# Expert pages loaded by kind instead of by half, a second set of down pages in both layers, and layer two's raw S5 matrices staged in DRAM

## The chip, the cores and the metric

One core of a Trainium2 chip runs the whole program. The metric is the device time of one execution in microseconds, the median of the runs shown. The engines named below are PE (matrix products), ACT (activations and copies out of PSUM), DVE (vector work), POOL and SP; SP does nothing here but issue transfers from DRAM into on-chip memory, in program order, and wait for semaphores between them. POOL issues a few small transfers through its own queue.

## What is computed

The reference is a two-layer encoder on 256 tokens of width 1024, all in float32. Each layer has four token mixers side by side (a short gated convolution, a bidirectional S5 recurrence, multi-head latent attention, a Hyena convolution by Fourier transforms), a merge, cross-attention to 256 memory tokens, and a mixture of 32 experts:

```python
x = x + merged @ w_mix_out[l]
x = x + cross_attention(rmsnorm(x, xa_norm[l]), mem_n, xa_w_q[l], xa_w_kv[l], xa_w_o[l])
x = x + hier_moe(rmsnorm(x, moe_norm[l]), ..., moe_w_gate[l], moe_w_up[l], moe_w_down[l])
# hier_moe, per expert e (each token goes to 2 of the 32):
hid = silu(t @ w_gate[e]) * (t @ w_up[e])      # 1024 -> 256, twice
out = out + (hid * combine[e]) @ w_down[e]     # 256 -> 1024
```

An expert's gate, up and down matrices are 1 MB each, so the experts of one layer are 100.7 MB of weights, read once per layer.

## The kernel before

**The experts.** The 32 experts are worked on in eight groups of four (`QUADS = 8`, numbered 0 to 7 below, `q` in the code). Tokens are gathered into 32 slots per expert. For one group PE makes, in this order: the first half of the gate and up products (`gate_up`, line 2081, first four of eight k tiles), the second half, the gather of the next group's tokens (line 2071), the transposes of the hidden values (2088), the scatter of the group before (2106), and the down product (`come_down`, 2099). ACT takes the silu of the gate product (line 938), DVE multiplies it with the up product (`expert_value`, line 1566), and ACT copies gathered tokens (930).

**The pages.** A group's gate and up weights fill two pages of 4.19 MB each, `gates` and `wide`. Each page holds one half of the k tiles of both matrices: a row of a transfer is 4 KB long (four k tiles of 256 columns of one expert and one partition), and two transfers (gate, up) fill a page. The down weights fill a page of four ring slots, in rows of 8 KB; the last group's are loaded in two column halves, rows of 4 KB. In layer one (`l = 0`) there is one down page (`first_page`, ring slots 0 to 3), so a group's down weights are asked for when the group before has made its down product. In layer two (`l = 1`) there is a second one (`other_page`: ring slots 4 and 5, `memT`, the normalized memory, and `both_dft`, the Fourier tables), since memory and tables are no longer needed there. It is filled for group 1 before the expert stage begins.

**SP's order in the expert stage.** For q = 1 to 7: wait for the first-half product of group q-1, load page one of group q; wait for the second-half product, load page two; wait for a down product, load a down page. At the end of layer one SP goes on with the weights of layer two (`w_in` chunks, ring slots 5, 1, 2, 3, 0), of which the first may start early and the others wait for the last down product.

**The S5 matrices.** The raw B and C matrices of a layer lie in DRAM in an order that makes rows of 64 and 256 bytes. SP loads them into ring slot 4: for layer one at the start (lines 494 and 499), for layer two when cross-attention of layer one has made its last product. DVE builds the block matrices from them (`s5_b_blocks`, `s5_c_blocks`, lines 1075 to 1091) at the end of layer one's expert stage, after the first-half product of group 7 and ahead of that group's `expert_value` in its program.

**The other lines that follow.** The first products of a layer are line 1666 (`project`), those of the S5 recurrence 1719 and 1732.

Of the kernel before, what the change touches and what calls it, by code (L numbers as in the profile page):

```python
# [23 lines left out]
P = 128  # L24
# [63 lines left out]
MORE_PE, MORE_ACT, MORE_DVE, MORE_LOADS = 1 + 6 * QUADS, 4 + 6 * QUADS, 1 + QUADS, 8 * QUADS  # L88
# [8 lines left out]
SLOT_OF = [5, 1, 2, 3, 0] + [(1, 2, 3, 5, 0)[i % 5] if i < len(IN_ORDER) else SLOTS_OF[CHUNKS[i][0]][CHUNKS[i][1]]  # L97
# [125 lines left out]
def encoder(nc, a, out):  # L223

    with ExitStack() as ctx:
# [62 lines left out]
        decay = view(both_dft, SLOT - TT * W, TT, W)  # L288
# [36 lines left out]
        b_raw = view(ring[:, S5_SLOT, :], 0, 2, ALL_TILES, 16)  # L325
        c_raw = view(ring[:, S5_SLOT, :], 1024, 2, 2 * WT, 64)
# [60 lines left out]
        gu_page = tuple(view(b, 0, QUAD, 2, KT // 2, FF) for b in (gates, wide))  # L387
# [20 lines left out]
        gu_loaded = [signal(f"expert_gate_up_{h}_loaded", 2 * QUADS, 16) for h in ("low", "high")]  # L408
# [8 lines left out]
        half_turned = semaphore("half_turned")  # L417
        cleared, set_up, angle_step = semaphore("cleared"), semaphore("constants_set"), semaphore("angle_step")
# [19 lines left out]
        moe_low, moe_gu = signal("expert_low_half_product", QUADS), signal("expert_gate_up_product", QUADS)  # L438
# [52 lines left out]
        def load_s5_b(eng, l):  # L491

            for ri, w in enumerate(("s5_b_re", "s5_b_im")):
                eng.dma_start(b_raw[:, ri, :, :], a[w][l].rearrange("d (t g) p h -> (g p) (d t) h", g=2)).then_inc(s5_b_loaded[l], 16)

        def load_s5_c(eng, l):

            for ri, w in enumerate(("s5_c_re", "s5_c_im")):
                eng.dma_start(c_raw[:, ri, :, :], a[w][l].rearrange("d (j q) h p -> (q h) (d j) p", q=8)).then_inc(s5_c_loaded[l], 16)


        def gate_up_of(w, l, q, h):

            half = slice(h * (KT // 2 * FF), (h + 1) * (KT // 2 * FF))
            return a[w][l][QUAD * q:QUAD * (q + 1)].rearrange("e (p k) c -> p e (k c)", p=P)[:, :, half]
# [6 lines left out]
        def _(sp):  # L512
# [37 lines left out]
            def gate_up(l, q, h):  # L550

                for j, w in enumerate(("moe_w_gate", "moe_w_up")):
                    sp.dma_start(gu_page[h][:, :, j].rearrange("p e k c -> p e (k c)"), gate_up_of(w, l, q, h)).then_inc(*gu_loaded[h].rise())

            def down(l, q, half=slice(0, SLOT), signal=None):

                for e in range(QUAD):
                    sp.dma_start(down_page(l, q)[e][:, half], down_of(l, QUAD * q + e)[:, half]).then_inc(signal or down_loaded[l][q % 2], 16)
# [5 lines left out]
            for l in range(DEPTH):  # L564
                begin_layer(*gu_loaded)
                for i, chunk in enumerate(CHUNKS):
# [4 lines left out]
                    elif l and SLOT_OF[i] == 5:  # L571
                        sp.wait_ge(*done(l - 1, LAST_USE[("xa_o", 1)]))
                    elif l:
                        sp.wait_ge(*moe_down(l - 1, QUADS))
                        sp.wait_ge(*more_over(l - 1, 1))
                    load(l, i)
                    if l == 0 and i == 0:
                        sp.wait_ge(cleared, 1)
                        load_small(sp, 0)
                    if l == 0 and i == 1:  # L580
                        load_s5_b(sp, 0)
                        load_s5_c(sp, 0)
# [38 lines left out]
        def _(g):  # L621
# [18 lines left out]
            for l in range(DEPTH):  # L640
                begin_layer(route_loaded)
                g.wait_ge(*vec["h"](l, KT))
                for dst, src in ((filter_w[0:HY_EMB, 0, :], a["hy_f_w1"][l]), (filter_w[:, 1, :], a["hy_f_w2"][l]),
# [5 lines left out]
                    g.dma_start(dst, src).then_inc(*route_loaded.rise())  # L649


        @block.scalar
        def _(sc):
# [80 lines left out]
            for l in range(DEPTH):  # L734
# [201 lines left out]
                for q in range(QUADS):  # L936
                    sc.wait_ge(*moe_gu(l, q + 1))
                    sc.activation(silu, psum[:, q % 2, 0:FF], ACT.Silu).then_inc(*act["silu"].rise())  # L938
# [8 lines left out]
                    sc.activation(hidT, psum[:, (q + 1) % 2, 0:FF].rearrange("p (a b) -> p a b", a=2),  # L947
                                  ACT.Identity).then_inc(*act["hidT"].rise())
                    if q == 4 and l + 1 < DEPTH:
                        s5_columns(l + 1, psum[:, (q + 1) % 2, FF:FF + P])  # L950
# [10 lines left out]
                with sc.Else():  # L961
                    with sc.Fori(0, MORE) as t:
# [7 lines left out]
                        for q in range(QUADS):  # L970
                            def half_of(h):

                                for j, w in enumerate(("moe_w_gate", "moe_w_up")):
                                    sc.dma_start(gu_page[1][:, :, j].rearrange("p e k c -> p e (k c)"), gate_up_of(w, l, q, h)).then_inc(more_loaded.sem, 16)

                            half_of(0)
                            for e in range(QUAD):
                                sc.dma_start(first_page[e], down_of(l, QUAD * q + e)).then_inc(more_loaded.sem, 16)
# [5 lines left out]
                            half_of(1)  # L984
# [1298 lines left out]
```

## Time and profile before

| | us |
|---|---|
| median of 3 runs (1521.1 to 1522.28) | 1522.16 |
| the profiled execution | 1520.09 |
| its span, first to last instruction | 1518.3 |
| PE busy | 1361.7 |
| DVE busy | 742.7 |
| ACT busy | 468.0 |
| on the chain that ended last: PE 68%, DMA 22% of the span | |

A profile is one execution. Its page gives the busy time of each engine, the span in 40 equal slices of 38 us, the transfers, and the chain of work that ended last, followed back from the end. PE is busy for 90% of the span, but a chain through PE is not bound by PE everywhere: in two stretches, the expert stages, the chain runs through a transfer.

### The profile page before, as it was taken

The numbers are of one execution on the slowest core, as the hardware profiler recorded it, in microseconds if no ns is written. First come the engines' busy times: TensorE is split into PE (matmuls) and PEld (weight loads), VectorE is DVE, ScalarE is ACT, GpSimd is POOL, SyncE is SP. The second block draws the span as 40 slices with busy tenths as digits, with TensorE's granted clock in tenths as the row PEclk, the third lists the DMA queues.
The fourth block names the chain that finished last, engine by engine and source line by source line (L and its number), as shares of the span: only waits on it lengthen the run. The fifth ranks groups of instructions, "written<-read, shape, count | busy, mean of one in ns | idle before, by whom it ended". The sixth has DMA issues, their size and how long they took to land.

```text
span 1518.3 us, 19293 instructions
## 1 busy us (share of the span) xinstructions
PE 1361.7 (90%) x7891; PEld 1016.0 (67%) x7891; DVE 742.7 (49%) x1394; ACT 468.0 (31%) x932; POOL 25.2 (2%) x48
## 2 busy tenths in 40 slices
PE   7999999999999977765799999999999998767677
PEld 6788888867889743432378888888678897433344
DVE  6797978569721420200229968784796225000002
ACT  3632676352101310200035346762520022100011
POOL 5000000000000000000010000000000000000000
PEclk9999999999999988898799999999999999998789
DMA  9444443521374469999955454545204924999995
GB/s 248 153 118 139 139 139 114 153 91 67 112 270 173 139 254 413 413 412 414 410 163 158 118 156 122 139 132 151 86 28 155 336 88 197 375 412 412 415 407 222
DMA packets 191163, 328.12 MB, mean 216 GB/s; under 512 B 48709, under 2 KB 135315, under 8 KB 183774
## 3 DMA queue, kind: packets, MB, share of 16 engines
q1 hardware_dynamic: 189022, 324.68, 60.9%
q0 software_dynamic: 1472, 1.57, 0.5%
q8 instruction: 66, 1.08, 0.3%
q10 hardware_dynamic: 576, 0.57, 0.1%
q14 instruction: 27, 0.22, 0.0%
HBM read 325.75 MB, written 1.05 MB: 215 GB/s over the span
## 4 chain that ended last, share of the span: by engine, by line
PE 68%; DMA 22%; DVE 6%; ACT 2%; issue 1%; SPq 0%; ACTq 0%; DVEq 0%
PE psum L1666 43%; DMA wide<-in_moe_w_up 21%; PE psum L2081 6%; PE psum L1732 2%; PE psum L2025 2%; PE psum L1927 2%; PE psum L1892 1%; PE psum L1755 1%; PE psum L1908 1%; PE psum L1719 1%; PE psum L1959 1%; PE psum L2106 1%; PE psum L1684 1%; PE psum L1766 1%; PE psum L1779 1%
## 5 line engine op out<-in xcount | busy, mean ns | idle before, releaser
L1666 PE MATMUL psum<-hT,ring 128*128 128x256 f32 x2464 | 542.2, 380 | 1.3 <-DVE hT L1144 1.3
L1666 PEld LDWEIGHTS psum<-hT,ring 128*128 128x128 f32 x2464 | 463.4, 189 | 76.6 <-issue 13.3
L2081 PE MATMUL psum<-wide,arena 128*32 128x512 f32 x512 | 86.7, 839 | 75.7 <-DMA wide<-in_moe_w_up 75.7
L1566 DVE TENSOR_TENSOR arena<-arena,psum 128x256 f32<-128x256 f32 x16 | 9.8, 610 | 240.2 <-ACT arena L938 240.2
L2081 PEld LDWEIGHTS psum<-wide,arena 128*32 128x32 f32 x512 | 19.7, 146 | 142.1 <-DMA wide<-in_moe_w_up 88.6
L1666 PE MATMUL psum<-wide,ring 128*128 128x256 f32 x512 | 113.2, 380 | 0.0
L657 ACT ACTIVATE arena<-psum 128x512 f32<-128x512 f32 (+2 forms) x76 | 41.2, 553 | 221.1 <-PE psum L1666 165.9
L1666 PEld LDWEIGHTS psum<-wide,ring 128*128 128x128 f32 x512 | 96.5, 190 | 14.2 <-issue 1.6
L2081 PE MATMUL psum<-gates,arena 128*32 128x512 f32 x512 | 68.4, 682 | 40.1 <-DMA gates<-in_moe_w_up 38.8
L1580 DVE COPY rope_t<-psum 128x512 f32<-128x512 f32 x16 | 11.1, 692 | 153.9 <-PE psum L2099 153.9
L938 ACT ACTIVATE arena<-psum 128x256 f32<-128x256 f32 x16 | 6.1, 384 | 251.9 <-PE psum L2081 251.9
L1265 DVE TENSOR_TENSOR_SCAN arena<-s_col,arena 128x256 f32<-128x256 f32 x128 | 81.1, 675 | 0.1
L2081 PEld LDWEIGHTS psum<-gates,arena 128*32 128x32 f32 x512 | 20.2, 122 | 86.3 <-issue 84.4
L2071 PEld LDWEIGHTS psum<-arena 128*128 128x128 f32 x512 | 62.3, 203 | 12.4 <-issue 12.4
L2071 PE MATMUL psum<-arena 128*128 128x128 f32 x512 | 65.1, 289 | 2.0 <-DVE arena L1538 2.0
L2106 PE MATMUL psum<-arena,rope_t 128*128 128x256 f32 x256 | 58.0, 380 | 1.8 <-DVE rope_t L1580 1.8
L2099 PE MATMUL psum<-ring,arena 128*32 128x512 f32 x448 | 58.2, 595 | 1.5 <-ACT arena L947 1.5
L657 ACT ACT_TABLE_LOAD x46 | 59.0, 1283 | 1.4 <-PE psum L1755 0.6
L1248 DVE TENSOR_TENSOR arena<-psum,arena 128x512 f32<-128x512 f32 x64 | 44.1, 690 | 28.8 <-PE psum L1719 15.5
L1666 PE MATMUL psum<-arena,ring 128*128 128x256 f32 x256 | 56.4, 380 | 0.0
L1666 PEld LDWEIGHTS psum<-arena,ring 128*128 128x128 f32 x256 | 48.5, 190 | 8.1 <-issue 1.7
L2106 PEld LDWEIGHTS psum<-arena,rope_t 128*128 128x128 f32 x256 | 47.4, 190 | 9.4 <-ACT rope_t L952 3.6
(359 smaller groups left out, 1771.7 us busy)
## 6 DMA issues: line engine op xcount, KB each, us to landing
ring<-in_w_in SPq DMA_DIRECT2D x64, 1024.0 KB, 5.8
ring<-in_moe_w_down SPq DMA_DIRECT2D x50, 1024.0 KB, 17.6
gates<-in_moe_w_gate SPq DMA_DIRECT2D x16, 2048.0 KB, 19.8
gates<-in_moe_w_up SPq DMA_DIRECT2D x16, 2048.0 KB, 24.5
wide<-in_moe_w_gate SPq DMA_DIRECT2D x16, 2048.0 KB, 19.2
wide<-in_moe_w_up SPq DMA_DIRECT2D x16, 2048.0 KB, 23.9
ring<-in_s_w_glu SPq DMA_DIRECT2D x8, 1024.0 KB, 5.0
ring<-in_w_mix_out SPq DMA_DIRECT2D x8, 1024.0 KB, 5.2
```

Of the source, the lines that this page charges most:

```text
L657: sc.activation(dst, src, func, **kw).then_inc(*sig.rise())
L1248: step(v.tensor_tensor(prod[:, 0], bu, cos, ALU.mult))
L1265: step(v.tensor_tensor_scan(prod[:, 1, ri], decays, prod[:, 0, ri], 0.0, ALU.mult, ALU.add))
L1666: ins = pe.matmul(out, w[:, k, c0:c0 + m], rhs[:, k, :], start=k == 0, stop=k == nk - 1)
L1684: ins = pe.matmul(b[:, 0:T], ones[:], squares[:, k, :], start=k == 0, stop=k == KT - 1)
L1732: ins = pe.matmul(psum[rows, 4, 0:T], cT[:, ri * 2 * WT + d * WT + j, rows], of[q][:, ri, :], start=n == 0, stop=n == 3)
L1927: finish(pe.matmul(b, table, (of_sin if i // 2 else of_cos)[:, i % 2, :], start=True, stop=True))
L2025: ins = pe.matmul(b[:, h * XD:(h + 1) * XD], memT[:, k, t * P:(t + 1) * P], w[:, k, XD:], start=k == 0, stop=k == KT - 1)
L2071: ins = pe.matmul(psum[:, 2 + k // 4, (k % 4) * P:(k % 4 + 1) * P], h_tok[:, t, k, :], pick[:, t, QUAD * q:QUAD * (q + 1), :].rearrange("p ...
L2081: ins = pe.matmul(psum[rows, b, :].rearrange("p (a c) -> p a c", a=2), hg[:, h * (KT // 2) + k, rows], gu_page[page][:, e, :, k, :], start ...
L2099: ins = pe.matmul(psum[rows, 2 + i, :], hidT[:, f, rows], page[e][:, f * D + i * 512:f * D + (i + 1) * 512], start=f == 0, stop=f == 1)
L2106: ins = pe.matmul(psum[:, 4 + m // 2, (m % 2) * T:(m % 2 + 1) * T], y_row[:, m * P:(m + 1) * P], back[:, q, :], start=first and m % 2 == 0 ...
```

## The change

- A page holds one kind: `gates` all eight k tiles of the gate matrices of four experts, `wide` the same of the up matrices. One transfer of 4.19 MB fills a page, in rows of 8 KB. PE makes the gate product, then the up product, each of 8 k tiles in pieces of 256 columns instead of 4 k tiles in pieces of 512. The gate product lies in PSUM bank 0 and the up product in bank 1 for every group. ACT's silu waits for the gate product alone, DVE's `expert_value` for the silu and the up product.
- Both layers use the two down pages. POOL copies the normalized memory and the tables into a DRAM tensor `kept` during layer one; SP waits for that (`saved`) before it fills `other_page`, and loads both back after the fifth weight chunk of layer two. The users of memory and tables in layer two wait for that.
- POOL copies layer two's raw S5 matrices into `kept[2]`, laid out by partitions, during layer one. SP loads them from there in two transfers with rows of 4 KB, into columns of `arena`, ahead of the up page of group 7 of layer one. Since these columns held the slot selections, SP waits for the gather of group 7 (`moe_hg`) first.
- Chunks of layer two in ring slots 0 to 3 wait for the down product of group 6; only the fifth, in slot 5, waits for the last one. The order of the first five slots is 0, 1, 2, 3, 5.
- A path for crowded experts, which is not taken with these inputs, is adapted too.

```diff
+        kept = nc.dram_tensor("kept", (3, P, SLOT), F32, kind="Internal").ap()
-        def down_page(l, q):
-            return other_page if l == DEPTH - 1 and q % 2 else first_page
+        def down_page(q):
+            return other_page if q % 2 else first_page
...
+        s5_raw = [arena[:, 2048:2048 + SLOT] if l else ring[:, S5_SLOT, :] for l in range(DEPTH)]
...
-        gu_page = tuple(view(b, 0, QUAD, 2, KT // 2, FF) for b in (gates, wide))
+        gu_page = tuple(view(b, 0, QUAD, KT, FF) for b in (gates, wide))
...
             def gate_up(l, q, h):
-                for j, w in enumerate(("moe_w_gate", "moe_w_up")):
-                    sp.dma_start(gu_page[h][:, :, j].rearrange("p e k c -> p e (k c)"), gate_up_of(w, l, q, h)).then_inc(*gu_loaded[h].rise())
+                sp.dma_start(gu_page[h].rearrange("p e k c -> p e (k c)"), gate_up_of(h, l, q)).then_inc(*gu_loaded[h].rise())
...
-                    elif l and SLOT_OF[i] == 5:
-                        sp.wait_ge(*done(l - 1, LAST_USE[("xa_o", 1)]))
+                    elif l and SLOT_OF[i] < 4:
+                        sp.wait_ge(*moe_down(l - 1, QUADS - 1))
...
+                    if l and chunk == ("in_h", 2):
+                        sp.dma_start(tables, kept[1][:, 0:6 * P + TT * W]).then_inc(tables_back, 16)
+                        sp.dma_start(memT[:].rearrange("p k t -> p (k t)"), kept[0]).then_inc(mem_back, 16)
...
                 sp.wait_ge(*done(l, ("xa_o", 3)))
-                if l + 1 < DEPTH:
-                    load_s5_b(sp, l + 1)
-                    load_s5_c(sp, l + 1)
-                else:
-                    down(l, 1)
+                if l == 0:
+                    sp.wait_ge(saved, 6 * 16)
+                down(l, 1)
                 for q in range(1, QUADS):
-                    sp.wait_ge(*moe_low(l, q))
+                    sp.wait_ge(*moe_gate(l, q))
                     gate_up(l, q, 0)
-                    sp.wait_ge(*moe_gu(l, q))
+                    sp.wait_ge(*moe_up(l, q))
+                    if q == QUADS - 1 and l + 1 < DEPTH:
+                        sp.wait_ge(*moe_hg(l, 2 * QUADS))
+                        for half, loaded in ((0, s5_b_loaded), (1, s5_c_loaded)):
+                            cols = slice(1024 * half, 1024 * (half + 1))
+                            sp.dma_start(s5_raw[l + 1][:, cols], kept[2][:, cols]).then_inc(loaded[l + 1], 16)
                     gate_up(l, q, 1)
                     if q == QUADS - 1:
-                        sp.wait_ge(*moe_down(l, q - 1 if l + 1 == DEPTH else q))
+                        sp.wait_ge(*moe_down(l, q - 1))
                         down(l, q, slice(0, D))
                         down(l, q, slice(D, 2 * D), last_down_loaded[l])
-                    elif l + 1 < DEPTH:
-                        sp.wait_ge(*moe_down(l, q))
-                        down(l, q)
                     elif q < QUADS - 2:
                         sp.wait_ge(*moe_down(l, q))
                         down(l, q + 1)
... (POOL, after its small loads of a layer)
+                if l == 0:
+                    load_s5_b(g, 1, view(kept[2], 0, 2, ALL_TILES, 16), saved)
+                    load_s5_c(g, 1, view(kept[2], 1024, 2, 2 * WT, 64), saved)
+                    g.wait_ge(mem_scaled, KT)
+                    g.dma_start(kept[0], memT[:].rearrange("p k t -> p (k t)")).then_inc(saved, 16)
+                    g.wait_ge(angle_step, 11)
+                    g.dma_start(kept[1][:, 0:6 * P + TT * W], tables).then_inc(saved, 16)
... (ACT)
-                    sc.wait_ge(*moe_gu(l, q + 1))
-                    sc.activation(silu, psum[:, q % 2, 0:FF], ACT.Silu).then_inc(*act["silu"].rise())
+                    sc.wait_ge(*moe_gate(l, q + 1))
+                    sc.activation(silu, psum[:, 0, 0:FF], ACT.Silu).then_inc(*act["silu"].rise())
... (DVE)
                     if last:
-                        v.wait_ge(*moe_low(l, QUADS))
+                        v.wait_ge(*moe_gate(l, QUADS))
                         ready_link(v.memset(b_blk, 0.0))
                         s5_b_blocks(l + 1)
                         s5_c_blocks(l + 1)
                     v.wait_ge(*act["silu"](l, q + 1))
-                    result("hid", expert_value(q % 2), settle=False)
+                    v.wait_ge(*moe_up(l, q + 1))
+                    result("hid", expert_value(), settle=False)
... (PE)
-                def gate_up(b, h, page):
-                    for k in range(KT // 2):
+                def gate_up(b, page):
+                    for k in range(KT):
                         for e in range(QUAD):
                             rows = slice(SLOTS * e, SLOTS * (e + 1))
-                            ins = pe.matmul(psum[rows, b, :].rearrange("p (a c) -> p a c", a=2), hg[:, h * (KT // 2) + k, rows],
-                                            gu_page[page][:, e, :, k, :], start=h == 0 and k == 0, stop=h == 1 and k == KT // 2 - 1)
+                            ins = pe.matmul(psum[rows, b, 0:FF], hg[:, k, rows], gu_page[page][:, e, k, :], start=k == 0, stop=k == KT - 1)
```

## Rows read from the trace of the kernel before

**Rows 1.** The page's slices of 38 us: share of the transfer engines, GB/s.

```profile
DMA  9444443521374469999955454545204924999995
GB/s 248 153 118 139 139 139 114 153 91 67 112 270 173 139 254 413 413 412 414 410 163 158 118 156 122 139 132 151 86 28 155 336 88 197 375 412 412 415 407 222
```

**Rows 2.** Chain that ended last, in order: start us, us, work; experts, one S5 product.

```profile
720.84 6.41 PE psum L2081 x32
727.68 23.58 DMA wide<-in_moe_w_up
751.30 6.54 PE psum L2081 x32
...
767.37 3.69 PE psum L2106 x16
...
825.77 1.86 PE psum L1732 x32
...
1469.00 6.09 PE psum L2081 x32
...
1489.75 3.69 PE psum L2081 x32
...
1502.90 3.69 PE psum L2106 x16
```

**Rows 3.** Windows: length, busy PE PEld DVE ACT POOL, granted clock, DMA share, GB/s.

```profile
1252.00:1260.00 8.00, 7.91 (x40) 6.79 (x41) 3.35 (x13) 4.13 (x9) 0.00 (x0) 1.00 1.01 426
1316.00:1324.00 8.00, 7.02 (x48) 2.98 (x49) 0.61 (x1) 0.38 (x1) 0.00 (x0) 0.73 1.01 421
577.00:594.00 17.00, 13.33 (x93) 6.57 (x91) 0.69 (x1) 1.47 (x3) 0.00 (x0) 0.90 1.02 408
...
752.00:760.00 8.00, 6.78 (x38) 2.08 (x31) 3.38 (x7) 0.77 (x2) 0.00 (x0) 0.68 1.03 404
```

**Rows 4.** Timeline, SP's issues in layer one: start us, us, instruction.

```profile
520.78 0.38 SPq L494 DMA_DIRECT2D ring<-in_s_b_re  x1
...
544.25 0.37 SPq L553 DMA_DIRECT2D gates<-in_moe_w_gate  x1
```

**Rows 5.** Windows: early in layer one, SP's S5 loads, the stream's start.

```profile
44.00:48.00 4.00, 4.00 (x20) 3.54 (x19) 2.95 (x7) 3.80 (x12) 0.00 (x0) 1.00 0.01 4
...
524.00:528.00 4.00, 3.40 (x31) 3.06 (x28) 2.40 (x12) 1.64 (x3) 0.00 (x0) 1.00 0.84 94
...
544.00:548.00 4.00, 4.00 (x40) 1.36 (x33) 0.00 (x0) 0.31 (x1) 0.00 (x0) 1.00 0.65 186
```

**Rows 6.** Timeline, PE at the end of layer two's expert groups.

```profile
1474.97 3.84 PE L2071 MATMUL psum<-arena 128*128 128x128 f32 x32
...
1485.87 3.62 PE L2081 MATMUL psum<-gates,arena 128*32 128x512 f32 x32
...
1499.89 0.11 PEld L2099 LDWEIGHTS psum<-ring,arena 128*32 128x32 f32 x2 [0.53 <-DMA both_dft<-in_moe_w_down]
```

**Rows 7.** Timeline, layer one: group 2's second half; DVE at group 7.

```profile
599.23 5.72 PE L2081 MATMUL psum<-wide,arena 128*32 128x512 f32 x32 [4.84 <-DMA wide<-in_moe_w_up]
...
745.32 1.76 DVE L1574 MEMSET gates<- 128x2048 f32 x1 [6.35 <-PE psum L2081]
...
752.90 2.06 DVE L1091 TENSOR_SCALAR gates<-ring,small 128x512 f32<-128x512 f32 x4
...
758.35 0.60 DVE L1566 TENSOR_TENSOR arena<-arena,psum 128x256 f32<-128x256 f32 x1 [3.39 <-ACT arena L938]
```

**Rows 8.** Timeline, layer one: POOL's last small load, PE's third weight chunk.

```profile
29.76 0.55 POOL L649 DMA_DIRECT2D bias<-in_moe_b_expert  x1
...
42.59 7.17 PE L1666 MATMUL psum<-hT,ring 128*128 128x256 f32 x32
```

**Rows 9.** Transfer issues: tensors, queue, count, KB each, median us to landing.

```profile
ring<-in_s_b_re SPq DMA_DIRECT2D x2, 256.0 KB, 7.6
...
route_w<-in_moe_w_expert POOLq DMA_DIRECT2D x2, 128.0 KB, 4.2
```

More of the change, by code:

```diff
@@ L323, in encoder @@
         ys = u_fwd
-        b_raw = view(ring[:, S5_SLOT, :], 0, 2, ALL_TILES, 16)
-        c_raw = view(ring[:, S5_SLOT, :], 1024, 2, 2 * WT, 64)
+        s5_raw = [arena[:, 2048:2048 + SLOT] if l else ring[:, S5_SLOT, :] for l in range(DEPTH)]
+        b_raw = [view(raw, 0, 2, ALL_TILES, 16) for raw in s5_raw]
+        c_raw = [view(raw, 1024, 2, 2 * WT, 64) for raw in s5_raw]
         b_blk = view(gates, 1024, 2, ALL_TILES, 2, 16)
@@ L407, in encoder @@
         slot_loaded = [semaphore(f"slot{s}_loaded") for s in range(RING)]
-        gu_loaded = [signal(f"expert_gate_up_{h}_loaded", 2 * QUADS, 16) for h in ("low", "high")]
+        gu_loaded = [signal(f"expert_{w}_loaded", QUADS, 16) for w in ("gate", "up")]
         down_loaded = [[semaphore(f"expert_down{l}_{n}_loaded") for n in ("even", "odd")] for l in range(DEPTH)]
@@ L489, in load_s5_par, with load_s5_b, load_s5_c, gate_up_of @@
                 eng.dma_start(s5_all[:, l, c:c + n], w).then_inc(s5_par_loaded[l], 16)
-        def load_s5_b(eng, l):
+        def load_s5_b(eng, l, dst, signal):
             for ri, w in enumerate(("s5_b_re", "s5_b_im")):
-                eng.dma_start(b_raw[:, ri, :, :], a[w][l].rearrange("d (t g) p h -> (g p) (d t) h", g=2)).then_inc(s5_b_loaded[l], 16)
-        def load_s5_c(eng, l):
+                eng.dma_start(dst[:, ri, :, :], a[w][l].rearrange("d (t g) p h -> (g p) (d t) h", g=2)).then_inc(signal, 16)
+        def load_s5_c(eng, l, dst, signal):
             for ri, w in enumerate(("s5_c_re", "s5_c_im")):
[L499 to L505, printed above, removed]
+                eng.dma_start(dst[:, ri, :, :], a[w][l].rearrange("d (j q) h p -> (q h) (d j) p", q=8)).then_inc(signal, 16)
+        def gate_up_of(h, l, q):
+            return a[("moe_w_gate", "moe_w_up")[h]][l][QUAD * q:QUAD * (q + 1)].rearrange("e (p k) c -> p e (k c)", p=P)
         def down_of(l, e):
@@ L970, in _, with load_page @@
                         for q in range(QUADS):
[L971 to L976, printed above, removed]
+                            def load_page(h):
+                                sc.dma_start(gu_page[1].rearrange("p e k c -> p e (k c)"), gate_up_of(h, l, q)).then_inc(more_loaded.sem, 16)
+                            load_page(0)
                             for e in range(QUAD):
-                                sc.dma_start(first_page[e], down_of(l, QUAD * q + e)).then_inc(more_loaded.sem, 16)
+                                sc.dma_start(other_page[e], down_of(l, QUAD * q + e)).then_inc(more_loaded.sem, 16)
                             sc.wait_ge(*more_pe(l, t * MORE_PE + (2 + 6 * q)))
@@ L1086, in s5_c_blocks @@
             def s5_c_blocks(l):
-                v.wait_ge(s5_c_loaded[l], 2 * 16)
+                v.wait_ge(s5_c_loaded[l], 16 if l else 2 * 16)
                 for ri in range(2):
                     for g in range(2):
-                        ins = v.tensor_scalar(c_blk[:, ri, :, g, :], c_raw[:, ri], half[g], 1.0 - 2.0 * ri, ALU.mult, ALU.mult)
+                        ins = v.tensor_scalar(c_blk[:, ri, :, g, :], c_raw[l][:, ri], half[g], 1.0 - 2.0 * ri, ALU.mult, ALU.mult)
                         if ri == 1 and g == 1:
@@ L1370, in attention @@
                             between(h)
+                if l:
+                    v.wait_ge(tables_back, 16)
                 def decayed(o, i):
@@ L1637, in _ @@
             for l in range(DEPTH):
-                begin_layer(product, s5_bu, s5_y, moe_hg, moe_low, moe_gu, moe_turn, moe_down, moe_back, moe_out)
+                begin_layer(product, s5_bu, s5_y, moe_hg, moe_gate, moe_up, moe_turn, moe_down, moe_back, moe_out)
                 def begin(job):
@@ L1923, in transform @@
                         pe.wait_ge(angle_step, 11)
+                    else:
+                        pe.wait_ge(tables_back, 16)
                     for i in range(4):
@@ L2009, in xa_keys @@
                     finish(ins)
-                pe.wait_ge(mem_scaled, KT)
+                if l == 0:
+                    pe.wait_ge(mem_scaled, KT)
+                else:
+                    pe.wait_ge(mem_back, 16)
                 xa_keys(0)
@@ L2164, in landed @@
                         return down_loaded[l][q % 2], 16 * QUAD * (q // 2 + 1)
-                    come_down(down_page(l, q), landed).then_inc(*moe_down.rise())
+                    come_down(down_page(q), landed).then_inc(*moe_down.rise())
                 pe.wait_ge(*act["y"](l, QUADS))
@@ L2225, in encoder @@
                 raise AssertionError(f"{sig.sem} rises {sig.count} times, not {DEPTH * sig.per_layer}")
-        for sig in [product, vector_step, route_loaded, moe_hg, moe_low, moe_gu, moe_turn, moe_down, moe_back, moe_out,
+        for sig in [product, vector_step, route_loaded, moe_hg, moe_gate, moe_up, moe_turn, moe_down, moe_back, moe_out,
                     *gu_loaded, s5_bu, s5_y, *act.values(), *vec.values()]:
```

65 lines of the change are left out of this document (34 added, 31 removed).

## The prediction, made before the change was run

> **What bounds the kernel now.** I read the page's slices first [rows 1]. Twice, for some 200 us, the transfer engines are busy for over 90% and move 407 to 415 GB/s: slices 15 to 19 and 35 to 38, counted from 0. These are the expert stages; elsewhere the engines are less than two thirds busy on the whole. The chain of waits says the same from PE's side [rows 2]: in each group of four experts PE waits some 23.6 us for the second page and then works about 6.4 us on it, and the landings come every 30.46 us (720.84 to 751.30). A group is 12.58 MB; over 30.46 us that is 413 GB/s. So inside an expert stage time is bytes over rate, and PE matters only after the last pages.
>
> Call u the landing of group 6's second page, 720.84 in layer one and 1469.00 in layer two [rows 2]. The last scatter begins 46.53 us after u in layer one (767.37), 33.90 in layer two (1502.90). This is the gap between the two forms of the down pages that the trace already holds: up to u both layers have moved six page pairs and five down pages; after u layer one still moves down 6, the pair of group 7 and down 7, layer two only the pair and down 7.
>
> The rate is read by window [rows 3]. Down pages, in rows of 8 KB, move at 426 and 421 GB/s; gate and up pages, in rows of 4 KB, at 408. The last down page, the same tensor in rows of 4 KB, moves at 404. So length of row, not tensor or place, separates them.
>
> **Part one: pages by kind, rows of 8 KB.** I take 423 GB/s for them, nearest to the down rows inside the stream (421), and 409 for the old ones. A pair of 8.39 MB then takes 19.83 us instead of 20.51, so six pairs up to u bring 4.1 us in each layer. Bounds: 0 (rate stays) to 5.2 (427).
>
> The Trainium skill, "DMA: Bandwidth & Descriptors", section "Bandwidth" (Why small descriptors are slow), puts a fixed cost of about 3 cycles on each packet besides one cycle for every 32 bytes. An estimate by that page: 8 KB as one packet takes 259 cycles, as two 262, so the pairs would gain 1.2% and not 3.4%, and the sum below would come to about 1513. The trace differs: 404 against 426 GB/s for one tensor [rows 3].
>
> PE makes each product in 64 pieces of 256 columns instead of 32 of 512. The S5 product at line 1732 has this shape (quarter-width weights, 256 columns) and needs 1.86 us for 32 pieces [rows 2], so 3.72 us for 64; the old half takes 3.62 [rows 6]. Cost 0.1 us, once where it delays the first request of a stage and once at its end; elsewhere transfers hide it.
>
> The silu moves off the end of each group: it starts after the gate product. From the end of the second product to the start of DVE's product is 0.5 us now (757.84 in [rows 2], 758.35 in [rows 7]). Inside the stage transfers hide this; at the ends it counts.
>
> **Part two: layer one with two down pages.** The 4.19 MB of down page 1 move ahead of the stage. They are asked for where the S5 loads stand now, at 520.78 [rows 4]; at 423 GB/s they take 9.9 us and are through by 533, while the stage's first request goes out at 544.25 [rows 4]: hidden, with 11 us to spare. The S5 loads that leave this place were hidden too and bring nothing.
>
> Layer one after u, in us from u:
> - +6.1: the second product of group 6 ends; it takes 6.09 [rows 2]. Now SP must also wait for the gather of group 7: it ends 3.84 us after 1474.97 [rows 6], at +9.8.
> - From request to flow takes 1.95 us: asked at 544.25, and the window to 548 holds 1.8 us of full flow [rows 4, 5]. The S5 bytes flow from +11.8. The gate page of group 7, asked for before u, ends its flow near +8.8 (a page's 9.9 after u, less about 1.1 from last byte to landing; that delay bounded by 0 and 1.95). So the engines stand idle for some 3 us (2 to 4): a wait that the change brings. The up page and down page 7 are queued behind it on SP.
> - S5 matrices, 1.05 MB in rows of 4 KB: 2.6 us, to +14.4. Up page: 9.9, to +24.3, seen at +25.4.
> - PE has made the gate product by +20.6: the analogous half ends at 1489.49 [rows 6]. After some 5 us of idleness the up product begins at 1.2 GHz (the clock granted in a window with such a landing is 0.73 of the full 2.4 [rows 3]); the nearest row, after 4.84 us, took 5.72 [rows 7]. It ends at +31.1.
> - DVE builds the S5 blocks after the gate product: 0.5 us later the first, and 9.64 us from 745.32 to the last one's end at 754.96 [rows 7]. So +30.8; the cover is 0.3 us. A faster up page would gain only that, a later gate product costs one for one.
> - From DVE's product to the last scatter: 767.37 - 758.35 = 9.02 [rows 2, 7]. Down page 7 has landed at about +36, before its product's second half. The last scatter begins at +40.2.
>
> So 46.5 - 40.2 = 6.3 us, bounds 5 to 6.7. With part one and the late first request layer one gains 6.3 + 4.1 - 0.1 = 10.3 us.
>
> **Layer two after u.** No S5 load, no gather wait. The up page now lands at about +19.9, before the gate product ends at +20.6; the up product ends at +24.3, the last scatter begins 9.1 us later, at +33.4. Before, the down product's second half had waited 0.53 us for its page, at +30.9 [rows 6]; that page's rows stay at 4 KB, but the stream ahead is a pair shorter. So 0.5 us, and 4.1 + 0.5 - 0.1 = 4.5.
>
> **What moves elsewhere, at nothing.** Weight chunks of layer two: four may now land before the last scatter; now too they are there when PE takes them up, so no wait is there to remove. Memory and tables come back (1.97 MB, under 6 us) behind the fifth chunk; the next chunk is asked for when the second is used up, 14 us into the layer. Banks, slot order and the path not taken change no wait on the chain.
>
> POOL's copies start after 30.3 us [rows 8] beside the first weight chunks. The same pieces from SP fill the engines for about 8 us (63, 84 and 52% of three windows, the middle one in [rows 5]). The engines are empty at 44 to 48 [rows 5], so chunks asked for early could land 8 us later at the worst; PE takes the third at 42.59 [rows 8] and the later ones from 50 on. I take 0, bound 2.4: the third chunk is the first of three queued ones and so lands well before 44. Below nothing is excluded: nothing leaves that stretch.
>
> **Sum.** 10.3 + 4.5 = 14.8 us off the profiled execution: 1520.09 - 14.8 = 1505.3 (its span was 1518.3). The median stands 2.07 above that execution, so 1522.16 - 14.8 = 1507.4.
>
> **Rivals.**
> 1. The row length brings nothing (the change doesn't do what it says): pages by kind move at 409 because one transfer serves four experts. For it: no such transfer is in the trace. Against: the same tensor at two row lengths [rows 3]. Only the reorder is left: layer one 5.9, layer two nothing, as its last down page then binds as before. 1516.3. Half the effect, as by the page's rule, gives 1512 to 1513.
> 2. Slower: SP stands at the wait for POOL's copies. In layer one it is ahead of down page 1 and so of the stage's first request. If they end at s, the stream starts at s + 2 and carries down page 1 as well (9.9 us): cost s - 534 once s passes 534. The gain is gone at s = 549, and at 552 the time is 1525. That needs 520 us for 10240 pieces of 64 and 256 bytes. For: no copy from DRAM to DRAM is in the trace. Against: such loads landed 7.6 us after issue from SP, and POOL's 1024 pieces of 128 bytes 4.2 us [rows 9]; ten times that is 42.
> 3. The idle 3 us in layer one don't come, or the up product is warm: DVE's blocks then bind, 0.3 us better, 1507. It changes nothing that can be measured.
>
> **How the numbers follow.** Forecast 0.75, with its own bounds: rate 420 to 427 moves the sum by +1.8 to -2.2, layer one's end by +1.3 to -0.3, the early chunks by up to 2.4. Rival 1 has 0.1 in full and 0.06 in part, rival 2 has 0.04; 0.05 is for what the trace doesn't show. The range, 1503 to 1515, takes in the forecast's bounds and the partial rate, not the full rivals. A measurement of this kernel tells some 0.2% (3 us) from no change. Faster by more than that: forecast and both forms of rival 1, 0.92; within: 0.04; slower: rival 2, 0.04.
>
> **What would show it.** Windows inside an expert stage at 421 GB/s or more, landings 29.7 us apart; layer one with a short drop of the transfers after its last gather, then its last scatter 40 us after u; layer two 33.4 after u. If the windows stay at 410, part one is wrong; if the first page request of layer one comes later than 24 us after cross-attention's last product, rival 2 holds; if PE waits for ring chunks before 60 us, the early cover is gone.

## The result, and the profile after

The changed kernel takes 1515.40 us (median of 6 runs, 1512.01 to 1517.35) beside 1522.22 for the kernel before (6 runs): a ratio of 0.9955, 95% interval 0.9939 to 0.9971. Run once more on another occasion it gave 1516.04 beside 1521.48, ratio 0.9949 (0.9931 to 0.9967). The change gains 7 us, half of the 14.8 that were predicted, and 1515.40 lies just above the predicted range.

The page of the changed kernel (slices of 38 us; queue: packets, MB, share) answers to [rows 1]:

```profile
GB/s 241 183 126 150 179 125 130 147 84 84 106 257 195 166 270 421 421 421 415 370 209 150 119 156 124 139 133 143 95 28 145 337 84 215 365 421 421 420 412 217
...
q8 instruction: 74, 1.21, 0.3%
```

The stages move 421 GB/s where they moved 410 to 415. The second line is new to this reading: instructions, too, come through the transfer engines. Queue q8 has 74 packets of 16 KB (66 before); a second instruction queue has 27 in both kernels. The 8 more packets go with 2048 more instructions of PE: 8915 products and as many weight loads, 7891 of each before.

The chain of the changed kernel (start us, us, work) answers to [rows 2]:

```profile
659.11 5.39 PE psum L2104 x64
...
688.93 6.06 PE psum L2104 x64
695.00 25.09 DMA wide<-in_moe_w_up
720.13 5.76 PE psum L2104 x64
...
730.60 14.85 DMA wide<-in_moe_w_up
745.50 5.09 PE psum L2104 x64
...
759.73 3.69 PE psum L2128 x16
763.42 3.41 issue
766.83 1.97 PE psum L1718 x16
...
775.29 14.06 PE psum L1684 x64
...
1400.74 5.15 PE psum L2104 x64
...
1432.00 6.57 PE psum L2104 x64
...
1461.82 5.33 PE psum L2104 x64
...
1495.07 3.69 PE psum L2128 x16
```

L2104 is the gate or up product, L2128 the scatter, L1718 a transpose at the start of layer two's work, L1684 its first projection (1666 before). Three things are to be seen. One: second pages land 29.8 us apart (659.11 to 688.93), but once in each layer 31.2 or 31.3 (688.93 to 720.13, and 1400.74 to 1432.00). Two: layer one's last scatter begins 39.60 us after u (46.53 before), layer two's 33.25 (33.90). Three: behind that scatter PE stands for 3.41 us for nothing that the chain names. In the chain before, layer two's first work follows its scatter (767.37, [rows 2]) so:

```profile
771.38 1.97 PE psum L1700 x16
...
779.83 14.07 PE psum L1666 x64
```

By stretches of the profiled executions, with the second profile of the changed kernel beside the first (differences from the kernel before, us):

| stretch | before | predicted | after | after, again |
|---|---|---|---|---|
| start to first projection | 24.52 | 0 | +1.5 | +1.4 |
| layer one, to the stage's first request | 519.73 | 0 | 0.0 | 0.0 |
| request to u, layer one | 176.59 | -4.0 | -2.2 | -2.3 |
| u to last scatter, layer one | 46.53 | -6.3 | -6.9 | -4.4 |
| last scatter to layer two's first projection | 12.46 | 0 | **+3.1** | **+4.5** |
| layer two, to the stage's first request | 512.37 | 0 | -0.3 | -0.8 |
| request to u, layer two | 176.80 | -4.0 | -2.3 | -2.7 |
| u to last scatter, layer two | 33.90 | -0.5 | -0.7 | -0.4 |
| last scatter to the end | 15.40 | 0 | +0.3 | +0.9 |
| sum (spans 1518.3, 1510.8, 1514.5) | | -14.8 | -7.5 | -3.8 |

The windows of the changed kernel (length, busy PE PEld DVE ACT POOL, granted clock, DMA share, GB/s) show where to look:

```profile
577.00:594.00 17.00, 13.17 (x135) 8.49 (x133) 0.69 (x1) 2.45 (x5) 0.00 (x0) 1.00 1.01 422
728.00:732.00 4.00, 4.00 (x28) 3.74 (x28) 0.00 (x0) 1.38 (x3) 0.00 (x0) 1.00 0.40 96
...
764.00:768.00 4.00, 1.17 (x11) 1.17 (x12) 0.15 (x1) 2.14 (x4) 0.00 (x0) 1.00 1.10 351
```

The first is the window that moved 408 GB/s in [rows 3]. The second is the drop that SP's new wait was to bring. In the third, just where PE stands idle, the transfer engines are full: they carry the weight chunks of layer two, which the change asks for early. In the kernel before, the window in which its last scatter begins was empty:

```profile
764.00:768.00 4.00, 3.09 (x27) 1.13 (x20) 0.69 (x1) 0.60 (x1) 0.00 (x0) 1.00 0.01 2
```

DVE at group 7 in the timeline of the changed kernel, beside [rows 7]: the memset, and the product of silu and up, for which DVE, done with the S5 blocks, now waits only 0.19 us for PE:

```profile
740.89 1.76 DVE L1591 MEMSET gates<- 128x2048 f32 x1 [3.22 <-PE psum L2104]
...
750.71 0.60 DVE L1583 TENSOR_TENSOR arena<-arena,psum 128x256 f32<-128x256 f32 x1 [0.19 <-PE psum L2104]
```

### The profile page after: what moved, and what is told of

Its sections match the earlier page's. It is cut to its first block, busy times and chain, and to the rows that moved or that the text cites. A ratio compares the mean times of both kernels' runs of the same rounds, so it can differ in the third digit from the quotient of the medians.

```text
span 1510.8 us, 21329 instructions
## 1 busy us (share of the span) xinstructions
PE 1358.6 (90%) x8915; PEld 1056.4 (70%) x8915; DVE 744.3 (49%) x1394; ACT 467.9 (31%) x932; POOL 31.7 (2%) x54
## 4 chain that ended last, share of the span: by engine, by line
PE 68%; DMA 21%; DVE 7%; ACT 2%; issue 1%; SPq 1%; ACTq 0%; DVEq 0%
PE psum L1684 43%; DMA wide<-in_moe_w_up 21%; PE psum L2104 6%; PE psum L1750 2%; PE psum L2048 2%; PE psum L1947 2%; PE psum L1910 1%; PE psum L1773 1%; PE psum L1926 1%; PE psum L2094 1%; PE psum L1737 1%; PE psum L1979 1%; PE psum L2128 1%; PE psum L1784 1%; PE psum L1797 1%
## 5 line engine op out<-in xcount | busy, mean ns | idle before, releaser
L1684 PE MATMUL psum<-hT,ring 128*128 128x256 f32 x2464 | 542.2, 380 | 1.3 <-DVE hT L1158 1.3
L1684 PEld LDWEIGHTS psum<-hT,ring 128*128 128x128 f32 x2464 | 463.4, 189 | 76.6 <-issue 13.3
L2104 PE MATMUL psum<-wide,arena 128*32 128x256 f32 x1024 | 84.9, 504 | 73.1 <-DMA wide<-in_moe_w_up 73.1
L2104 PEld LDWEIGHTS psum<-wide,arena 128*32 128x32 f32 x1024 | 39.8, 144 | 117.8 <-DMA wide<-in_moe_w_up 79.8
L1684 PE MATMUL psum<-wide,ring 128*128 128x256 f32 x512 | 113.2, 380 | 0.0
L1684 PEld LDWEIGHTS psum<-wide,ring 128*128 128x128 f32 x512 | 96.5, 190 | 14.2 <-issue 1.6
L2104 PE MATMUL psum<-gates,arena 128*32 128x256 f32 x1024 | 67.0, 420 | 34.5 <-DMA gates<-in_moe_w_gate 33.2
L2104 PEld LDWEIGHTS psum<-gates,arena 128*32 128x32 f32 x1024 | 41.3, 120 | 65.3 <-issue 50.7
L945 ACT ACTIVATE arena<-psum 128x512 f32<-128x512 f32 x32 | 19.1, 597 | 188.3 <-PE psum L2094 188.3
L2128 PE MATMUL psum<-arena,rope_t 128*128 128x256 f32 x256 | 58.0, 380 | 1.8 <-DVE rope_t L1598 1.8
L1684 PE MATMUL psum<-arena,ring 128*128 128x256 f32 x256 | 56.4, 380 | 0.0
L1684 PEld LDWEIGHTS psum<-arena,ring 128*128 128x128 f32 x256 | 48.5, 190 | 8.1 <-issue 1.7
L2128 PEld LDWEIGHTS psum<-arena,rope_t 128*128 128x128 f32 x256 | 47.4, 190 | 9.3 <-ACT rope_t L967 3.6
```

The source lines that it names most:

```text
L945: sc.activation(hg[:, 4 * i:4 * i + 4, :], psum[:, 2 + i, :].rearrange("p (k s) -> p k s", k=4), ACT.Identity).then_inc(*act["hg"].rise())
L1684: ins = pe.matmul(out, w[:, k, c0:c0 + m], rhs[:, k, :], start=k == 0, stop=k == nk - 1)
L2104: ins = pe.matmul(psum[rows, b, 0:FF], hg[:, k, rows], gu_page[page][:, e, k, :], start=k == 0, stop=k == KT - 1)
L2128: ins = pe.matmul(psum[:, 4 + m // 2, (m % 2) * T:(m % 2 + 1) * T], y_row[:, m * P:(m + 1) * P], back[:, q, :], start=first and m % 2 == 0 ...
```

## The experiments

### The layer boundary

Behind the last scatter PE branches around the path for crowded experts. **Theory A:** the instructions behind the branch come through the transfer engines and stand behind the queued chunk rows. **Rival B:** something else in the new order costs the 3 us. Two runs tell them apart. `late_chunks` lets only the first chunk go early:

```diff
-                    elif l and SLOT_OF[i] < 4:
+                    elif l and SLOT_OF[i] == 0:
                         sp.wait_ge(*moe_down(l - 1, QUADS - 1))
```

> Only the first weight chunk of layer two is still asked for early; the next three wait, as in the kernel before, until PE has passed the branch around the crowded path. In the changed kernel 15.56 us lie between layer one's last scatter and layer two's first projection, 3.1 more than before (12.46), and in them PE stands 3.41 us for nothing that the chain shows while four chunks are in flight. Theory A: after its branch PE fetches its instructions through the transfer engines, and the fetch stands behind the queued chunk rows. Then the gap goes, the stretch is 12.2 to 12.8 us, and the kernel is 2.5 to 3.3 us faster than the changed one (median about 1512.4). Rival B: the 3 us come from elsewhere in the new order (the tables, the sums on DVE): the stretch stays at 15 to 16 us and the time does not change. Rival C: A holds, but the late chunks are then missed by the first projections (fourth chunk landing later than PE wants it), and the gain is given back within 40 us.

`no_branch` keeps the early chunks:

```diff
-                with pe.If(flag < 1):
-                    pe.sem_inc(more_pe.sem, MORE * MORE_PE)
-                    pe.sem_inc(more_over.sem, 1)
-                with pe.Else():
...
+                pe.sem_inc(more_pe.sem, MORE * MORE_PE)
+                pe.sem_inc(more_over.sem, 1)
```

(and the same on ACT and DVE; the loads of `flag` and the crowded path go with the branch)

> The changed kernel with its chunks early, but without the crowded path and the branch around it on PE, ACT and DVE (that path, which these inputs do not take, is left out). Theory A (the fetch after a taken branch stands behind the chunk rows): the 3.41 us gap of PE goes although the chunks are in flight, last scatter to first projection 12.2 to 12.8 us. Rival B (something else in the new order): the stretch stays at 15 to 16 us. If the transfers in flight slow every fetch, branch or not: between 13 and 15.

The chain of the run with late chunks:

```profile
764.22 3.69 PE psum L2128 x16
768.81 1.97 PE psum L1718 x16
...
777.26 14.07 PE psum L1684 x64
```

The chain of the run without the branch (its scatter is L2077, the transpose L1667):

```profile
762.56 3.69 PE psum L2077 x16
766.25 1.75 PE psum L1667 x16
...
774.49 14.07 PE psum L1633 x64
```

With late chunks the gap falls from 3.41 to 0.90 us (764.22 + 3.69 to 768.81; the kernel before has 0.32) and the stretch is 13.04; without the branch the gap is gone although the chunks are in flight, and the stretch is 11.93. Each takes away one of the two causes, and either is enough. The packets of q8 in the kept traces show the wait itself. Counted from the start of the last scatter, the packet at the branch begins after 1.5 us in the kernel before, 2.2 with late chunks, and 4.5 and 4.4 in the two profiles of the changed kernel; in all of them PE goes on 2.4 to 2.7 us after the packet's start. Without the branch PE goes on at 766.25, and the next packet comes only at 769.63. So theory A is shown and B falls. C (late chunks missed by the projections) does not occur: from its first projection layer two takes 512.4 us to the stage's first request, 512.37 before. Timed, `late_chunks` has a median of 1513.29 (ratio 0.9934, 0.9913 to 0.9956); the gain over the changed kernel is of the expected sign, but its interval overlaps that kernel's.

### The length of a row

`half_rows` loads each page in two transfers:

```diff
-                sp.dma_start(gu_page[h].rearrange("p e k c -> p e (k c)"), gate_up_of(h, l, q)).then_inc(*gu_loaded[h].rise())
+                for n in range(2):
+                    cols = slice(n * KT // 2 * FF, (n + 1) * KT // 2 * FF)
+                    sp.dma_start(gu_page[h].rearrange("p e k c -> p e (k c)")[:, :, cols], gate_up_of(h, l, q)[:, :, cols]).then_inc(*gu_loaded[h].rise())
```

> The changed kernel, but each page by kind comes in two transfers that have rows of 4 KB again; bytes, order, products and pieces stay. If the row's length sets the rate (step a of the prediction): some 409 GB/s in the stage, landings of second pages 30.4 us apart instead of 29.8, the landing of group 6's second page 177.5 to 178.5 us after the stage's first request instead of 174.3, in both layers, and 8 to 9 us more in all (median about 1523.5, as slow as the kernel before or slower). Rival (one transfer for four experts is the cause, not the row): rate and landings as in the changed kernel, no difference beyond 1 us. A half effect (1.2 per cent on the pairs): 3 us.

The window of this run:

```profile
577.00:594.00 17.00, 13.20 (x120) 8.18 (x122) 0.69 (x1) 1.47 (x3) 0.00 (x0) 0.90 1.03 409
```

Its chain:

```profile
660.02 6.00 PE psum L2106 x64
...
690.42 6.15 PE psum L2106 x64
...
722.24 5.35 PE psum L2106 x64
```

409 GB/s again, landings 30.40 us apart, and the one long period is there too (31.82). From request to u it takes 178.1 us in layer one and 177.9 in layer two, 3.7 and 3.4 more than the changed kernel. The edit also doubles the number of transfers, but that is not the cause: down pages, in transfers of 1 MB with rows of 8 KB, moved 426 and 421 GB/s [rows 3]. The median is 1522.29, ratio to the kernel before 1.0007 (0.9993 to 1.0021). So the net gain is that of the rows; the rest of the change cancels out: in this profile layer one's end gains 5.5 us, and the layer boundary (4.7) and the long periods take it back.

### The one long period

**Theory F:** the instruction packets hold up one transfer engine, and a page has landed only when the last engine is through; the place in the program decides when that shows. The rival is the page itself, its address. In `no_branch`, layer one (with the same instructions up to its stage) has its long period at the same group, layer two, behind the removed branch, one group later (1430.26 to 1461.11, 30.85). `fewer_pieces` and `more_pieces` change the number of PE's instructions:

```diff
-                    for k in range(KT):
+                    for k in range(KT // 2):
...
```

> Gate and up products run over the first half of the contraction only (the second half is left out, so 32 pieces a product instead of 64); pages, requests and the rest stay. In the changed kernel one period between second pages is 31.2 us in each layer, the others 29.8; in layer one it is the one from group 5 to 6, in layer two from group 4 to 5, and without the branch the latter moved to the next group while layer one's stayed. Theory F: PE's instructions come through the same transfer engines (74 packets of that queue, 66 in the kernel before), the place in the program decides which engine they hold up, and the page waits for the engine furthest behind. Then with half the pieces the packets fall to about 66, the long period goes or moves to another group, and at most one is left in a layer; group 6's second page lands 172.8 to 173.2 us after the first request instead of 174.3 if it goes. Rival (the page itself, its address): the long period stays between groups 5 and 6 and between 4 and 5.

```diff
+                    for c in (slice(0, FF // 2), slice(FF // 2, FF)):
...
-                            ins = pe.matmul(psum[rows, b, 0:FF], hg[:, k, rows], gu_page[page][:, e, k, :], start=k == 0, stop=k == KT - 1)
+                                ins = pe.matmul(psum[rows, b, c], hg[:, k, rows], gu_page[page][:, e, k, c], start=k == 0, stop=k == KT - 1)
```

> Gate and up products in 128 pieces of 128 columns instead of 64 of 256; nothing is left out. Theory F (instruction packets hold up the page): the packets rise from 74 to about 90 and each layer shows two or more long periods, or one longer than 31.2, so that group 6's second page lands 175.5 to 178 us after the first request instead of 174.3. Rival (the page's address): one period of 31.2 in the same places, 174.3 as now. The products themselves grow from some 3.7 to 5 to 7.4 us at the full clock, which transfers hide inside the stage and which costs 1.5 to 4 us at each layer's end.

The chain of the run with half the pieces, then that of the run with twice as many:

```profile
657.96 3.69 PE psum L2104 x32
...
687.78 3.68 PE psum L2104 x32
...
717.59 3.62 PE psum L2104 x32
```

```profile
627.36 6.56 PE psum L2105 x128
...
658.69 6.27 PE psum L2105 x128
...
688.51 5.04 PE psum L2105 x128
...
718.27 5.37 PE psum L2105 x128
```

With half the pieces no period in either layer is longer than 30.02 us, u comes 173.1 and 172.8 us after the request (the changed kernel 174.4 and 174.5), and the instruction packets are 66. With twice as many they are 90, and the long period (31.33) moves two groups ahead; but there is still about one in each layer, not two, and u stays at 174.3 and 174.4. So the page's address is out. Both edits also change how long PE's products take, so by themselves they do not single out the packets.

The kept traces do. A transfer ends with sixteen reports on its semaphore, as many as there are transfer engines, and it has landed with the last of them. Here are the reports of the second pages of layer one, with the packets of q8 since the stage's first request:

| second page of group | 1 | 2 | 3 | 4 | 5 | 6 |
|---|---|---|---|---|---|---|
| before: packets so far | 1 | 2 | 3 | 4 | 5 | 6 |
| reports late by 1.5 to 2 us | 1 | 2 | 3 | 4 | 5 | 6 |
| changed: packets so far | 1 | 3 | 5 | 6 | 8 | 10 |
| reports late by 1.5 to 2 us | 1 | 3 | 5 | 6 | 8 | 6 |
| reports late by over 3 us | 0 | 0 | 0 | 0 | 0 | 2 |

Late is counted from the first report of the page. Up to the eighth packet each one makes one more report late; the ninth and tenth make two reports late twice over, and the page waits for these: that is the long period. It comes with the ninth packet in `no_branch` too, in layer two one group later, and in the run with twice as many pieces two groups earlier. There the sixteenth packet has come by u, and eight reports are late by over 3 us, none by more than 3.6: two rounds cost one step. With half the pieces there are seven packets up to u and no step. So theory F is shown. In `best` (below), whose PE program is that of the changed kernel, layer two's step was spread over two periods (30.69 and 30.24): its ninth packet made a report 2.9 us late, the tenth one 3.3.

### The end of layer one

The prediction put DVE's S5 blocks 0.3 us behind the up page, so that the 3 us in which the transfers stand idle would be worth nothing alone. `up_first` asks for the up page first:

```diff
+                        gate_up(l, q, 1)
                         sp.wait_ge(*moe_hg(l, 2 * QUADS))
...
-                    gate_up(l, q, 1)
+                    else:
+                        gate_up(l, q, 1)
```

> The changed kernel, but in layer one SP asks for group 7's up page before it waits for the gather and asks for the S5 matrices; DVE's order stays (S5 blocks, then the product of silu and up). The sum held that the blocks on DVE are only 0.3 us behind the path through the up page, so: the idle 3 us of the transfers go, the up page lands 20 us after u instead of 25.4, but the S5 matrices come some 5 us later too, the blocks end at +31 to +33 us, and the last scatter still begins 39 to 42 us after u (39.6 now). If the idle transfers alone were the bound: 36.5 to 37 us.

Its chain:

```profile
718.62 5.35 PE psum L2106 x64
...
727.76 12.26 DMA arena<-kept
...
748.63 0.61 DVE arena L1585
...
759.59 3.69 PE psum L2130 x16
```

Last scatter at +40.97: no gain. The chain now runs through the S5 load and DVE's blocks, and the product (L1585) waits for them until 748.63, +30.0. That step of the prediction is shown. The one execution took 1510.21 us, and its boundary 13.10 instead of 15.56: PE's packet begins only 2.0 us behind the start of the scatter.

`up_dve` also turns DVE's order round, and `best` adds the late chunks:

```diff
                         ready_link(v.memset(b_blk, 0.0))
-                        s5_b_blocks(l + 1)
-                        s5_c_blocks(l + 1)
...
                     result("hid", expert_value(), settle=False)
+                    if last:
+                        s5_b_blocks(l + 1)
+                        s5_c_blocks(l + 1)
```

> As the run that asked for the up page first, and DVE now multiplies silu and up for group 7 before it builds the S5 blocks (the memset stays ahead). With the up page first alone the last scatter stayed at +41.0 after group 6's second page, as the blocks on DVE end at +30. With both, DVE's product should begin near +25, the blocks (7.9 us) fill DVE's wait for the last down product, and the end is bound by down page 7, which lands near +32.5: last scatter at +34 to +36, 4 to 7 us better than the 39.6 to 42.3 of the runs with the changed kernel's order. If the S5 matrices land later than the product (after +25), the blocks end later than the down product and cost up to 3 us of that. PE's branch then falls again among the queued weight chunks, so its gap (1 to 3.4 us) stays.

> Up page first, DVE's product before the blocks, and three of the four early weight chunks back behind PE's branch. Sum of the single effects on the changed kernel (median 1515.4): layer one's end -4 to -6, the layer boundary -2.5 to -3: 1506.5 to 1509. In the profile: last scatter at +34 to +36, from it to layer two's first projection 12.5 to 13.1 us. If the two overlap (the branch no longer meets any chunk), only the first: about 1510.

The chain of `best`:

```profile
720.14 5.35 PE psum L2107 x64
...
739.86 15.21 DMA both_dft<-in_moe_w_down
755.11 3.62 PE psum L2124 x16
759.65 3.69 PE psum L2131 x16
763.68 1.97 PE psum L1721 x16
...
772.14 14.07 PE psum L1687 x64
```

The last scatter came at +37.7 in `up_dve` (one execution, 1511.53) and +39.5 here, not +34 to +36. The down page's second half is now last; it lands at +35.0, not +32.5. Part of that is a dip of the flow just behind u, in the windows of `best`:

```profile
720.00:724.00 4.00, 3.86 (x44) 2.07 (x48) 0.00 (x0) 0.00 (x0) 0.00 (x0) 0.61 0.98 330
```

PE, idle until the landing, then needs 3.62 us for the 16 pieces of that half, at a granted clock of 0.53 (nearly all at 1.2 GHz); all 32 take 3.62 us in the next chain below (757.58), at 1.00. The boundary is 12.49 us. The time, 1507.46 (ratio 0.9899, 0.9883 to 0.9916), lies in the forecast, but in part by luck: beside the two profiles of the changed kernel (below), the boundary gives 3.1 and 4.4 us instead of 2.5 to 3, layer one's end 0.1 and 2.6 instead of 4 to 6.

The last three runs, on one chip, were to say what is a kernel's and what is one execution's.

> The changed kernel once more, unchanged, beside the two runs below on one chip. Median 1513.5 to 1516.5 as before (1515.4). If the long periods come from the place in the program, they stand again between groups 5 and 6 of layer one and 4 and 5 of layer two (31.1 to 31.4 us). The gap of PE at the layer boundary is again over 3 us, and from group 6's second page to the last scatter of layer one 39.5 to 42.5 us. The first projection begins between 24 and 28 us whatever the kernel, as in the eight runs seen, so the start of the profiled run (26.05 against 24.52 before) says nothing on POOL's copies.

> Up page first and DVE's product before the blocks, chunks early as in the changed kernel. In the single profile the last scatter came 37.8 us after group 6's second page, and the branch met the chunks' end only (gap 1.15 us). Median 1510 to 1513, 2.5 to 5 us better than the changed kernel; if the single profile was a lucky one, 1513 to 1515.

> All three edits together. Median 1506 to 1509 as before, 2 to 5 us better than the run without the late chunks. Layer boundary 12.4 to 13.1 us, layer one's end bound by the landing of down page 7 (34 to 35.5 us after group 6's second page), last scatter at +37 to +40.

The stretches of the kernel before are those of its one profile:

| kernel | median us | ratio to before (95%) | u to last scatter | scatter to projection |
|---|---|---|---|---|
| before | 1521.48 | | 46.53 | 12.46 |
| changed, again | 1516.04 | 0.9949 (0.9931 to 0.9967) | 42.13 | 16.93 |
| `up_dve_timed` | 1511.37 | 0.9932 (0.9916 to 0.9949) | 39.68 | 14.42 |
| `best_again` | 1508.30 | 0.9911 (0.9898 to 0.9924) | 40.04 | 12.38 |

The changed kernel's long periods stood where they were expected (31.05 in layer one, 31.11 in layer two). The chain of its second profile:

```profile
719.92 5.79 PE psum L2104 x64
...
746.91 6.00 PE psum L2104 x64
...
757.58 3.62 PE psum L2121 x32
762.05 3.69 PE psum L2128 x16
765.74 3.37 issue
769.11 3.38 PE psum L1718 x16
```

The gap comes again, and the transposes behind it take 3.38 us at a granted clock of 0.55, instead of 1.97 at 1.00. The three edits of `best` together gain 7.7 us on the changed kernel.

## Why the prediction was wrong, point by point

- **The step that failed is "What moves elsewhere, at nothing"**, in its first sentence: chunks of layer two may land before the last scatter, and nothing is there to lose. That weighed only who waits for the chunks. It did not ask whom they delay: PE's fetch behind the branch. The boundary grew by 3.1 and 4.5 us in the two profiles, where the sum had 0. The Trainium skill, "Runtime: NRT & Kernel Launch", section "Instruction fetch mechanics", says that a taken branch breaks the sequential prefetch, and that a target outside the two blocks held has to be fetched by a transfer before work goes on. The trace agrees: PE goes on 2.4 to 2.7 us after its packet begins, whenever that is, and without the branch it goes on at once, before any packet.
- **Part one: the rate was right, its worth was not.** 422 GB/s and 29.8 us a period were forecast as 423 and 29.7; `half_rows` prices the rows at 3.4 to 3.7 us a layer, the sum had 4.1. But 2.2 to 2.7 came, as one period of each stage grew by 1.3 to 1.5 us with the pieces that the pages by kind need. The prediction counted these pieces as 0.1 us of PE and left out that they are instructions, which the transfer engines carry: a second step that failed. Rival 1 falls: the two row lengths differ by 3.2% here (422 to 409). The estimate of 1.2% by the Trainium skill, "DMA: Bandwidth & Descriptors", section "Bandwidth", falls with it.
- **Layer one after u: the mechanism was right, its size depends on the execution.** SP's wait, the drop of the transfers (0.40 of their capacity in the window at 728), the up page at +25.4 and DVE's cover (0.19 us for 0.3) are as worked out. Four profiles with this order and these rows give 39.6, 42.0, 42.1 and 42.3 against the predicted 40.2: the up page lands between +25.4 and +27.3, and its product took 5.1 to 6.5 us instead of 5.72. The gain was 4.2 to 6.9, not a firm 6.3. That the first profile came so near to 40.2 is partly luck. The sum's 1.1 us from last byte to landing has no row: in the trace the reports follow the transfers' last packets by some 0.45 us, and the sixteen reports of a second page lie 1.8 to 3.4 us apart.
- **Layer two after u** came as predicted: 33.25 and 33.49 for 33.4.
- **POOL's copies** (0, bound 2.4): from the first projection to the stage nothing changed (519.73, 519.70, 519.74). The first projection itself began between 24.18 and 27.95 us in twelve profiles that all have the copies; the kernel before has one profile, 24.52. Whether the +1.5 of the two profiles is the change's or the execution's is open.
- **Rival 2** (SP at the wait for `saved`) did not occur, and **rival 3** not by itself; `up_first` made its case, and it was worth no more than was said (+40.97, inside the spread above).

## What to carry over

Count what a moved transfer delays, not only who waits for it: instructions use the same engines, so here a queue filled early made the branch behind it 3 us dearer. Count the instructions, too, that a change adds to a stage bound by transfers: here doubling the pieces brought each stage to its ninth packet and cost 1.3 to 1.5 us, doubling them once more cost nothing further up to u. And where the sum rests on a stretch behind an idle engine, take the spread of several rows for it, not the nearest one.

## What the runs showed of the hardware

The packets of q8 follow PE's instructions: 66, 74 and 90 packets, 8 more for 2048 more instructions and 16 more for another 4096, so 256 instructions in 16384 bytes. The Trainium skill, "Runtime: NRT & Kernel Launch", section "Instruction fetch mechanics", gives that number for a 16 KiB block. PE's gap at the branch was 0.2 to 1.0 us where its packet began up to 2.2 us behind the start of the scatter, and 3.4 us where it began after 4.4 or 4.5, behind the queued weight chunks (1.1 in `up_dve`, whose scatter took 6.0 us). In layer one's stage each packet made one of the sixteen reports of a page some 1.5 to 2 us late, the first eight each another one; the ninth began a second round. That costs the stage one step of 1.3 to 1.5 us, not a lower rate: before and behind the step the periods are 29.8 us.
